# Two transformer blocks on one core: the order of the work in two expert loops, and how the residual enters the last sum

### Which function is being tuned?

```python
# first block: hidden width 1024
gt = xb @ w_gate[e] + b_gate[e];  up = xb @ w_up[e] + b_up[e]
hdn = (up + 1.0) * (gt * jax.nn.sigmoid(SWIGLU_ALPHA * gt))      # after clipping
h = h + sum over the chosen experts of  gate * (hdn @ w_down[e] + b_down[e])

# second block: hidden width 512, no bias
hdn = silu(xb @ w_gate_experts[e]) * (xb @ w_up_experts[e])
x = x + sum over the chosen experts of  gate * (hdn @ w_down_experts[e])     # the output
```

### Which lines change?

The second loop gets the order of the first: for expert p `gate_up(p)`, `scatter(p-1)`, `back_turn(p)`, `gather_rows(p+1)`, `hid_turn(p)`, `turn_rows(p+1)`, `down(p)`. In both loops the steps for an expert behind the last are left out. The second block's four PSUM sums begin as a product of the identity matrix with h instead of zeros, in f32; at the end VectorE copies banks 0 and 1 and ScalarE banks 2 and 3 to h, and four transfers of 256 columns store them, in place of two additions and two transfers of 128 rows.

```diff
             experts(1, lambda s: sp.wait_ge(sem("dense2"), last_use[s]))
-            for a in range(TT):
-                sp.wait_ge(sem("moe_out"), 4 + a + 1)
-                sp.dma_start(out[0, a * P:(a + 1) * P, :], h[:, a, :]).then_inc(sem("stored"), 16)
-            sp.wait_ge(sem("stored"), 16 * TT)
+            rows_out = out[0].rearrange("(a p) n -> p a n", p=P)
+            for b, who, n in ((2, "d2_copied", 17), (0, "moe_out", 5), (3, "d2_copied", 18), (1, "moe_out", 6)):
+                sp.wait_ge(sem(who), n)
+                sp.dma_start(rows_out[:, :, T * b:T * (b + 1)], h[:, :, T * b:T * (b + 1)]).then_inc(sem("stored"), 16)
+            sp.wait_ge(sem("stored"), 16 * 4)
...
 # ScalarE, second loop
-                    def overlapped(p, n, s0, prev=None):
+                    def chained(p, n, s0, ahead=True):
                         sigmoid(q, p, n, s0)
-                        leave_rows(q, p + 1)
-                        if prev:
-                            leave_y(q, *prev)
+                        leave_back(q, p)
+                        if ahead:
+                            leave_rows(q, p + 1)
                         leave_hid(q, p)
-                        leave_back(q, p)
+                        leave_y(q, p, n, s0)
...
+                    after(act, k, q, "pe", "scattered", E - 1)
...
+                if k == 1:
+                    for b in range(2, 4):
+                        act.copy(h[:, :, T * b:T * (b + 1)], bank(b).rearrange("p (a n) -> p a n", a=TT)).then_inc(sem("d2_copied"), 1)
...
 # VectorE, behind the second loop
-                    for a in range(TT):
-                        row = h[:, a, :].rearrange("p (t n) -> p t n", t=4)
-                        tt(row, ps[:, 0:4, 256 * a:256 * (a + 1)], row, ALU.add).then_inc(sem("moe_out"), 1)
+                    for b in range(2):
+                        dve.tensor_copy(h[:, :, T * b:T * (b + 1)], bank(b).rearrange("p (a n) -> p a n", a=TT))\
+                            .then_inc(sem("moe_out"), 1)
...
 # TensorE, the sums' first value
+                    if k == 0:
+                        pe.matmul(by_tile, nothing[:, 0:P], nothing[:, None, :].broadcast_to([P, TT, T]), start=True, stop=True)
+                    else:
+                        pe.matmul(by_tile, ident[:, :], h[:, :, T * b:T * (b + 1)], start=True, stop=True)
...
 # TensorE, first loop
-                    def chained(p, prev):
+                    def chained(p, prev, ahead=True):
...
-                        gather_rows(q, p + 1)
+                        if ahead:
+                            gather_rows(q, p + 1)
                         after(pe, k, q, "act", "back", p)
                         hid_turn(q, p)
-                        turn_rows(q, p + 1)
+                        if ahead:
+                            turn_rows(q, p + 1)
                         down(q, p, *main(p, 0))
...
 # TensorE, second loop
-                    def overlapped(p, n, s0, prev=None):
+                    def chained(p, n, s0, prev, ahead=True):
                         gate_up(q, p, *main(n, s0))
-                        gather_rows(q, p + 1)
-                        if prev:
-                            down(q, prev[0], *main(*prev[1:]))
-                        turn_rows(q, p + 1)
-                        if prev:
-                            after(pe, k, q, "act", "back", prev[0])
+                        if prev is not None:
+                            scatter(q, prev)
+                        back_turn(q, p)
+                        if ahead:
+                            gather_rows(q, p + 1)
+                        after(pe, k, q, "act", "back", p)
                         hid_turn(q, p)
-                        if prev:
-                            scatter(q, prev[0])
-                        after(pe, k, q, "act", "hid", p)
-                        back_turn(q, p)
+                        if ahead:
+                            turn_rows(q, p + 1)
+                        down(q, p, *main(n, s0))
```

More of the change, by code:

```diff
@@ L237, in two_blocks @@
         OWN = (["gated", "gated", "gate_min", "clip", "prod", "hidden", "hid"], ["gated", "gated", "prod", "hidden"])
-        AHEAD = ("one_hot", "picked", "rows", "gathered", "turned")
         STEPS = {"act": ["rows", "sigmoid", "back", "hid", "y"], "pe": ["gathered", "turned", "back", "hid", "scattered"]}
@@ L243, in count @@
             if q[0] == "m":
-                before = 0 if k == 0 else E + 1 if step in AHEAD else E
+                before = 0 if k == 0 else E
                 return (2 if step in ("one_hot", "gated") else 1) * (p + 1 + before)
@@ L606, in experts, with chained @@
                 if k == 0:
-                    def chained(p):
+                    def chained(p, ahead=True):
                         sigmoid(q, p, p, 0)
                         leave_back(q, p)
-                        leave_rows(q, p + 1)
+                        if ahead:
+                            leave_rows(q, p + 1)
                         leave_hid(q, p)
@@ L644, in experts @@
                     last.then_inc(sem("x_act"), 1)
-                    with act.Fori(EXTRA_AT + 1, E) as p:
+                    with act.Fori(EXTRA_AT + 1, E - 1) as p:
                         chained(p)
+                    chained(E - 1, False)
                 else:
-                    def overlapped(p, n, s0, prev=None):
+                    def chained(p, n, s0, ahead=True):
                         sigmoid(q, p, n, s0)
-                        leave_rows(q, p + 1)
-                        if prev:
-                            leave_y(q, *prev)
+                        leave_back(q, p)
+                        if ahead:
+                            leave_rows(q, p + 1)
                         leave_hid(q, p)
-                        leave_back(q, p)
-                    overlapped(0, 0, 0)
+                        leave_y(q, p, n, s0)
+                    chained(0, 0, 0)
                     with act.Fori(0, E // 2 - 1) as n:
[L658 to L661, removed]
+                        chained(2 * n + 1, n, 3)
+                        chained(2 * n + 2, n + 1, 0)
+                    chained(E - 1, E // 2 - 1, 3, False)
+                    after(act, k, q, "pe", "scattered", E - 1)
                 act.wait_ge(sem("list"), k + 1)
@@ L671, in experts @@
                         leave_y(q, p, p, 0)
+                        if k == 1:
+                            after(act, k, q, "pe", "scattered", p)
+                if k == 1:
+                    for b in range(2, 4):
+                        act.copy(h[:, :, T * b:T * (b + 1)], bank(b).rearrange("p (a n) -> p a n", a=TT)).then_inc(sem("d2_copied"), 1)
             experts(0, lambda a: act.wait_ge(sem("residual"), 3 + a))
@@ L1108, in at, with chained @@
                         return dve.value_load(lst[0:1, ds(p + ORDER, 1)], min_val=0, max_val=E - 1)
-                    def chained(p):
-                        own_e, next_e = at(p), at(p + 1)
+                    def chained(p, ahead=True):
+                        own_e = at(p)
+                        next_e = at(p + 1) if ahead else None
                         gate(q, p, own_e, own_e)
-                        choose(q, next_e)
+                        if ahead:
+                            choose(q, next_e)
                         activate(q, p, p, 0)
-                        choose_bias(q, next_e)
+                        if ahead:
+                            choose_bias(q, next_e)
                         leave(q, p)
-                        gather(q, p + 1)
+                        if ahead:
+                            gather(q, p + 1)
                     def chained_with_extra(p):
@@ L1172, in experts, with chained @@
                     chained_with_extra(EXTRA_AT)
-                    with dve.Fori(EXTRA_AT + 1, E) as p:
+                    with dve.Fori(EXTRA_AT + 1, E - 1) as p:
                         chained(p)
-                    after(dve, k, q, "dve", "picked", E)
+                    chained(E - 1, False)
                 else:
[L1177 to L1180, removed]
+                    def chained(p, n, s0, ahead=True):
                         gate(q, p, p, p)
-                        if n is not None:
-                            after(dve, k, q, "pe", "hid", p - 1)
+                        if ahead:
+                            choose(q, p + 1)
                         activate(q, p, n, s0)
-                        gather(q, p + 1)
-                    overlapped(0, None, 0)
+                        if ahead:
+                            gather(q, p + 1)
+                    chained(0, 0, 0)
                     with dve.Fori(0, E // 2 - 1) as n:
-                        overlapped(2 * n + 1, n, 3)
-                        overlapped(2 * n + 2, n + 1, 0)
-                    overlapped(E - 1, E // 2 - 1, 3)
+                        chained(2 * n + 1, n, 3)
+                        chained(2 * n + 2, n + 1, 0)
```

(39 more changed lines are left out.)

### Where does the old version spend its time?

The page is one execution under the profiler, slowest core; times in us unless marked ns, Lnnn a source line. Parts: engine busy times, 40 slices in busy tenths (PEclk is TensorE's granted clock), DMA queues, the critical chain, the costliest instruction groups (busy, mean ns, idle before and its releaser), DMA issues.

```text
span 1816.5 us, 28720 instructions
## 1 busy us (share of the span) xinstructions
PE 1700.5 (94%) x12156; PEld 773.5 (43%) x12156; DVE 394.6 (22%) x946; ACT 248.5 (14%) x528; POOL 28.0 (2%) x107
## 2 busy tenths in 40 slices
PE   8989999999999999999999999999989888888887
PEld 4533333333333333333333336656446555555554
DVE  3542111121212111112121122432331111111111
ACT  2311111111211101000000012031011111111111
POOL 3020000000000000000000000000000000000000
PEclk9999999999999999999999999999989999999999
DMA  9549999999999997999999995321268999999997
GB/s 312 207 139 427 429 429 428 428 429 428 429 428 429 429 419 324 430 428 428 428 428 430 427 388 186 139 93 47 96 266 367 428 428 428 430 428 428 428 429 307
DMA packets 72726, 655.24 MB, mean 361 GB/s; under 512 B 13184, under 2 KB 14992, under 8 KB 35440
## 3 DMA queue, kind: packets, MB, share of 16 engines
q1 hardware_dynamic: 69936, 651.91, 86.4%
q0 software_dynamic: 528, 1.98, 0.4%
q10 hardware_dynamic: 2224, 0.79, 0.2%
HBM read 653.62 MB, written 1.05 MB: 360 GB/s over the span
## 4 chain that ended last, share of the span: by engine, by line
PE 64%; DMA 32%; DVE 2%; SPq 1%; issue 1%; ACT 0%; DVEq 0%
PE ps L1615 27%; DMA ring<-in_w_up_experts 18%; DMA ring<-in_w_up 14%; PE ps L1917 6%; PE ps L1977 6%; PE ps L1648 4%; PE ps L1600 3%; PE ps L1447 3%; PE ps L1697 2%; PE ps L1675 2%; PE ps L1515 2%; PE ps L1624 1%; PE ps L1609 1%; PE ps L1758 1%; PE ps L1663 1%; SPq L358 1%
## 5 line engine op out<-in xcount | busy, mean ns | idle before, releaser
L1615 PE MATMUL ps<-ring,Z 128*64 128x512 f32 x3072 | 679.3, 596 | 13.6 <-DMA ring<-in_w_up 13.0
L1615 PEld LDWEIGHTS ps<-ring,Z 128*64 128x64 f32 x3072 | 213.7, 137 | 451.6 <-issue 416.3
L1648 PE MATMUL ps<-ring,Z 128*32 128x128 f32 x4096 | 246.7, 408 | 62.7 <-DMA ring<-in_w_gate_experts 33.2
L1648 PEld LDWEIGHTS ps<-ring,Z 128*32 128x32 f32 x4096 | 147.8, 126 | 152.6 <-DMA ring<-in_w_up_experts 44.2
L1977 PE MATMUL ps<-ring,xT 128*128 128x512 f32 (+1 forms) x256 | 105.7, 567 | 0.0
L1600 PE MATMUL ps<-h,Z 128*32 128x256 f32 (+1 forms) x792 | 103.7, 475 | 1.8 <-DVE Z L991 1.8
L1021 DVE TENSOR_SCALAR Z<-ps 128x512 f32<-128x512 f32 x32 | 22.1, 692 | 357.4 <-PE ps L1615 357.4
L1033 DVE TENSOR_TENSOR Z<-Z,ps 128x128 f32<-128x128 f32 x32 | 9.2, 288 | 294.9 <-ACT Z L585 294.9
L1023 DVE TENSOR_SCALAR Z<-ps 128x512 f32<-128x512 f32 x32 | 22.1, 692 | 228.1 <-PE ps L1615 228.1
L1977 PEld LDWEIGHTS ps<-ring,xT 128*128 128x128 f32 x256 | 47.6, 190 | 48.9 <-issue 48.2
L589 ACT COPY Z<-ps 128x256 f32<-128x256 f32 x64 | 23.8, 372 | 322.5 <-PE ps L1656 322.5
(11 more groups left out here) (418 smaller groups left out, 1155.2 us busy)
## 6 DMA issues: line engine op xcount, KB each, us to landing
ring<-in_w_gate SPq DMA_DIRECT2D x64, 2048.0 KB, 18.7
ring<-in_w_up SPq DMA_DIRECT2D x64, 2048.0 KB, 21.8
ring<-in_w_down SPq DMA_DIRECT2D x64, 2048.0 KB, 18.9
ring<-in_w_gate_experts SPq DMA_DIRECT2D x32, 2048.0 KB, 17.0
ring<-in_w_up_experts SPq DMA_DIRECT2D x32, 2048.0 KB, 21.5
ring<-in_w_down_experts SPq DMA_DIRECT2D x32, 2048.0 KB, 13.0
ring<-in_w_in SPq DMA_DIRECT2D x12, 2048.0 KB, 12.2
ring<-in_w_out SPq DMA_DIRECT2D x4, 2048.0 KB, 19.7
```

The costliest lines, as they stand in the source:

```text
L1615: last = pe.matmul(dst[CAP * j:CAP * (j + 1)], lhsT, rhs(j), start=start, stop=True, skip_group_check=True)
L1648: last = pe.matmul(bank(4)[CAP2 * t:CAP2 * (t + 1), P * s:P * (s + 1)], picked[:, chunk * CAP2:(chunk + 1) * CAP2], v[:, c, t:512:4], star ...
```

### How fast was the old version?

| | |
|---|---|
| median time of 3 runs | 1819.67 us (1818.61 to 1819.94) |
| the profiled execution: time, span | 1818.37 us, 1816.5 us |
| busy share of the span: TensorE, VectorE, ScalarE | 94%, 22%, 14% |
| transfers over the span: mean rate | 361 GB/s |
| rate in the stretch 1700 to 1798 us (second expert loop) | 429 GB/s, share of the transfer engines 1.01 |
| granted TensorE clock in that stretch | 1.00 |
| the second loop's third-last and last `up` seen by TensorE at | 1769.03 and 1798.40 us |
| its last `scatter` in the chain | 1809.46 us for 1.18 us |

### What was expected?

The prediction took the second loop to be bound by its weight stream, with gains only at its edges and elsewhere: 5.5 + 2 + 1.5 + 0.5 = 9.5 us, giving 1810.2 us, range 1806.5 to 1815.0.

### Faster or slower?

The edit hardly moved the run time (-0.19%).

The changed kernel takes 1815.92 us (median of 10 runs, 1813.91 to 1817.78) against 1819.57 us before (10 runs, 1818.04 to 1820.44): the ratio is 0.9981, 95% interval 0.9973 to 0.9989, so 3.65 us faster where 9.5 us were forecast.

What follows compares the result with a forecast made beforehand.

Steps and rivals of the forecast that it cites:

- The second loop is bound by its weight stream, and the new order adds nothing in the steady state: Second loop: two experts take 29.4 us, TensorE idles 1.04 us before each up product; the new order is worth nothing there.
- The stream starves for about 5 us at its start, and ends some 5.5 us sooner when chained: Start of the second loop's weight stream: about 5 us idle from a late down reload; chained, it ends 5.5 us sooner.
- The last expert of the second loop saves 2 us net: End of second loop: gather, down(E-2) and transposes leave the path, two ScalarE copy waits come in; 2 us saved net.
- The end of the first loop saves 1.5 us: End of first loop: gather and turn go (1.87 and 0.75 us), copies give back about 1 us; 1.5 us saved.
- which the TensorE-bound middle passes on: Middle part between the two loops: bound by TensorE, so it passes on the 1.5 us saved at the first loop's end.
- The end is 0.5 us better: Kernel's end: copies on two engines, but four smaller stores, taken as 0.5 us better.
- The identity products are free: Start of the second block's sums: the identity products fit into TensorE's wait for the routing and cost nothing.
- Slower, if TensorE's chained step exceeds the stream's 14.7 us: Second loop: chained step with exposed waits takes 15.2 us, TensorE bounds all 32 experts, about 1838 us; chance of slower 0.04.

### Why the kernel gained 3.7 us and not 9.5

**Main cause: a new wait behind the first loop took back most of what the second block gained.** Between the two loops lies the middle part, which begins with transposes of h and 16 products. In the changed kernel TensorE stands idle for 5.21 us between the first loop's last scatter and these transposes, though the first half of their input is ready after about 1 us (before the change the idle time was 1.39 us, and the input was what ended it). Behind it the granted clock is 0.50, and the 16 products take 10.2 us. What stands between scatter and transposes is a branch over TensorE's code for an overflow list of experts, which is empty with these inputs. With nothing changed but the length of that skipped code, the same 28,594 instructions took 1808.45 us instead of 1815.92: in the profiled executions the idle time was 0.99 us, the clock stayed at 1.00, and the 16 products took 7.1 us. From the last scatter's start to the products behind the first 16 that is 8.0 us less (4.2 of idle time, and 3.8 in the transposes and products behind it). The 7.5 us between the two medians are thus what the place of the code costs in all; they are not the wait alone, since these two executions differ also by 1.8 us later in the middle part and by 1.3 us at the end. With the first loop alone set back as before, the kernel took 1810.27 us and TensorE idled 1.38 us.

That the wait depends on the place of the code is shown by these runs. What TensorE waits for is inferred, but by several agreeing rows: the profile shows no releaser; a transfer on the instruction queue begins inside the wait, in two kernels 0.9 us apart, and TensorE goes on 2.5 us after it in both; and in the kernels without the wait none begins between the scatter and the transposes. The Trainium skill, "Runtime: NRT & Kernel Launch", section "Instruction fetch mechanics", says that instructions are fetched in sequence in blocks of 16 KiB, and that a taken branch whose target is not in the loaded part forces a fetch before the engine goes on. This case's traces agree with it: 30 instruction transfers moved 0.49 MB, some 16 KB each, and the wait went when the branch was shortened. The length of the branch alone does not make the wait, for the kernel before skips the same long code without it. That the removed gather itself makes the wait is ruled out, since it is missing in the kernel with the shortened code too. Nor is it enough that the last expert's pass stands as separate code: with the gather put back into that code the additional transfer began 4 us ahead of the scatter, under TensorE's work, and the idle time was 1.38 us. It stays open why the transfer itself begins only 1.6 us (with the old end) and 2.6 us (changed kernel) behind the scatter.

The steps of the prediction:

- *The second loop is bound by its weight stream, and the new order adds nothing in the steady state.* Right: two experts take 29.4 us in both, and the wait ahead of the up products is 1.05 us (before 1.04).
- *The stream starves for about 5 us at its start, and ends some 5.5 us sooner when chained.* Right in kind, a little small: from the loop's first gate product to the last up weights it takes 443.80 us instead of 450.42, 6.6 us less. One step of the new order does not do it: with the first expert's down product alone moved forward in the kernel before, the stretch shrank by 1.5 us only, and the gap came one expert later. That kernel's time did not change (ratio 1.0001), but in its profiled execution the end was 2.0 us longer, which hides the 1.5 us.
- *The last expert of the second loop saves 2 us net.* Right: 10.14 us from the last up weights to the last scatter's end, before 12.24.
- *The end of the first loop saves 1.5 us.* Right for the work: without the gather and its transposes for an expert behind the last, TensorE reaches the last scatter 1.45 us sooner. The step that failed is the clause that follows: "which the TensorE-bound middle passes on". The middle's first instruction came 5.2 us after the scatter's end instead of 1.4, and its first products ran at half the clock, +5.9 us in this stretch of the profiled execution. The forecast priced the instructions that leave, and not that the code behind them moves.
- *The end is 0.5 us better.* Wrong in sign, and it was a guess without a row: 7.6 us from the last scatter to the end of the span, before 5.9. With the old end put back into the changed kernel it was 5.9 again, but the medians (1814.75 and 1815.92 us) do not separate the two. About 0.4 us belongs to the four stores (6.3 us in the kernel with the shortened skipped code). The remaining 1.4 is a tail on the transfers, seen in the profiled executions in which a 16 KB instruction transfer begins within the stores: three with four stores (7.6 to 7.9 us), and one with the old two (7.8 us). In the three executions in which none does, the end takes 5.9 to 6.3 us. So the tail is not peculiar to the new end. That the transfer causes it was not isolated.
- *The identity products are free.* Agrees: from the router's logits to the first rank product it takes 4.29 us in both traces.
- *Slower, if TensorE's chained step exceeds the stream's 14.7 us.* Did not happen: while TensorE caught up, a step took 12.7 to 12.8 us. The price of that case does not follow from its own figures, either: 0.5 us over 32 experts is 16 us, so some 1836 us and not 1838.

Without the wait the kernel gains what was forecast and a little more: with the shortened skipped code it is 11.1 us below the kernel before (1819.51 in the same session), where 9.5 were forecast. In part that is luck: 2.1 us of it lie behind the first loop's last scatter (13.0 us to the products behind the first 16, before 15.1), in the profiled execution, because the clock did not fall there and the idle time was 0.4 us shorter, and the forecast had no term for either.

### What carries over to other kernels?

When a change moves code, look at every place where an engine branches over a block that is normally skipped: compare its idle time ahead of the next instruction, with the releaser "issue", and the starts of the instruction queue's transfers; a kernel with the same instructions and a shorter skipped block shows what the placement costs. Here a ring of buffers reloaded strictly in order starved at its start, because an expert's last-used slot was freed one step late, though the steady state is bound by the stream; and mending the first step alone moved the gap to the second. Do not judge an order by its steady state alone.

### What did the runs show that was not expected?

- The same instructions, executed in the same order, differ by 7.5 us in 1816 with the length of code that is never executed.
- An instruction transfer of 16 KB within the last stores goes with a tail: in the changed kernel 1.4 us at 26 GB/s, where the stores move at some 290 to 370. Where this transfer begins ahead of the stores there is no tail, and the slowest of the four stores lands after 2.8 us instead of 4.3.
- An idle time of 1.4 us ahead of the middle's first products was followed by a lower granted clock in three kernels (16 products in 8.8 us in the kernel before and in the one with a single down product moved, 8.7 us with the first loop set back) and not in a fourth (7.1 us, with the last expert's pass apart and its gather in it); after 4.2 us the products took 9.7, after 5.2 us 10.2.
